# Prompt attention: four transposes alternated with four wide matmuls on TensorE

## What was changed

`score`, `turn` and `values` become generators that stop after each matmul or transpose. In the loop, TensorE skips the separate `turn` and `score` of a step, and at `values` it issues one transpose, then one matmul of the score, and so on: transpose, score, transpose, score, transpose, values, transpose, values. The matmul with the mask goes out together with the first matmul of its score. The lead-in keeps the old order. The semaphores and their counts are the same; `turned` is raised by the last transpose, as before.

```diff
--- before.py
+++ after.py
@@ -11,6 +11,8 @@
 
 
 
+
+import itertools
 
 import concourse.bass as bass
 from concourse import mybir
@@ -1357,6 +1359,7 @@
                 if c == i // QB:
 
                     pe.matmul(o[:, x1 - x0 - P:x1 - x0], ident_r[:], mask_r[:], start=False, stop=False)
+                yield
                 pe.matmul(o[:, 0:x1 - x0], q, kX[e][:, x0:x1], start=False, stop=True).then_inc(S["scored"], 1)
 
             def turn(j, idx):
@@ -1367,7 +1370,9 @@
                 wait_past(pe, S["lo_ready"], n + 1 - bank_reuse(idx))
                 for q in range(diag_of(idx), QB):
                     last = pe.transpose(ps_t[turn_bank(idx)][:, P * q:P * q + P], probs[b][:, q, P * kt:P * kt + P], ident[:])
-                last.then_inc(S["turned"], 1)
+                    if q == QB - 1:
+                        last.then_inc(S["turned"], 1)
+                    yield
 
             def values(j, idx):
                 n, head = number(j, idx), idx // SLOTS
@@ -1382,17 +1387,32 @@
                 a, o = P * diag_of(idx), ps_o[blk % 2]
                 final = kt == QB * (b + 1) - 1
                 pe.matmul(o[:, a:], v[e][:, kt, :], pT_hi[idx % 4][:, a:], start=(kt == 0), stop=False)
+                yield
                 pe.matmul(o[:, a:], v[e][:, kt, :], pT_lo[idx % 4][:, a:], start=False, stop=final).then_inc(S["valued"], 1)
+
+            def alternate(*parts):
+
+                for _ in itertools.zip_longest(*parts):
+                    pass
+
+            def chain(*parts):
+                for part in parts:
+                    yield from part
+                    yield
 
             def step(j, last, what, n, g):
                 if what == "prepare":
                     prepare(j, n, g)
                 elif what == "score":
-                    score(j, n)
+                    alternate(score(j, n))
                 elif what == "turn":
-                    turn(j, n)
+                    alternate(turn(j, n))
                 elif what == "values":
-                    values(j, n)
+
+                    end = PAIR if last else PAIR + SLOTS
+                    parts = [score(j, n + LEAD)] if n + LEAD < end else []
+                    others = [turn(j, n + AHEAD)] if n + AHEAD < end else []
+                    alternate(*others, chain(*parts, values(j, n)))
                 elif what == "inverse_turn":
                     m = block_no(j, n)
                     pe.wait_ge(S["inv2_ready"], m + 1)
@@ -1412,7 +1432,8 @@
 
             def body(j, last):
                 for what, n, g in attention_steps(j, last):
-                    step(j, last, what, n, g)
+                    if what not in ("turn", "score"):
+                        step(j, last, what, n, g)
             pe.wait_ge(S["consts"], 2 * QB + 1)
             pe.wait_ge(S["ready"], 4)
             for what, n, g in lead_in():
```

## What the kernel has to compute

```python
def fox_block(q, k, v, fq, fk, q_pos, k_pos):
    s = jnp.einsum('bqhd,bkhd->bhqk', q, k, preferred_element_type=jnp.float32) * (HEAD_DIM ** -0.5)
    s = s + jnp.swapaxes(fq, 1, 2)[..., :, None] - jnp.swapaxes(fk, 1, 2)[..., None, :]
    mask = (k_pos[None, :] <= q_pos[:, None])[None, None]
    p = jax.nn.softmax(jnp.where(mask, s, -jnp.inf), axis=-1)
    return jnp.einsum('bhqk,bkhd->bqhd', p.astype(v.dtype), v)
```

## Baseline

| | |
|---|---|
| time, median of 3 | 3524.69 us (3519.19 to 3528.65) |
| span of the profiled execution | 3511.3 us (its own device time is not listed beside the three timed ones) |
| prompt attention, first to last transpose | 742 to 1429 us |
| busy in it: TensorE, its weight loads, VectorE, ScalarE | 661, 553, 583, 569 us of 687 |
| granted TensorE clock in it | 0.98 of full speed |

### One profiled run, no edit

The page is one execution under the profiler, slowest core; times in us unless marked ns, Lnnn a source line. Parts: engine busy times, 40 slices in busy tenths (PEclk is TensorE's granted clock), DMA queues, the critical chain, the costliest instruction groups (busy, mean ns, idle before and its releaser), DMA issues. The chain is left out here.

```text
span 3511.3 us, 61012 instructions
## 1 busy us (share of the span) xinstructions
PE 3187.4 (91%) x22604; PEld 2932.6 (84%) x22604; DVE 1989.2 (57%) x3345; ACT 1445.7 (41%) x2433; POOL 268.0 (8%) x273
## 2 busy tenths in 40 slices
PE   4999997589999999786895999999999999999997
PEld 2999997168877788554785999999999999999997
DVE  4656663568887789443563445454445445454443
ACT  2344442068877788333232323323232322323231
POOL 0000001011111111110000000020002000020001
PEclk7999998689999999898997999999999999999999
DMA  5566565844343431696777322252223322242221
GB/s 189 200 224 239 204 226 172 283 106 118 82 117 82 116 82 35 200 327 216 201 224 234 104 84 84 86 183 87 86 90 138 131 84 84 93 176 94 85 84 38
DMA packets 350295, 499.23 MB, mean 142 GB/s; under 512 B 24944, under 2 KB 282488, under 8 KB 343481
## 3 DMA queue, kind: packets, MB, share of 16 engines
q1 hardware_dynamic: 338253, 453.81, 41.3%
q0 software_dynamic: 11904, 43.79, 3.4%
HBM read 377.14 MB, written 107.95 MB: 138 GB/s over the span
## 5 line engine op out<-in xcount | busy, mean ns | idle before, releaser
L2272 PE MATMUL c_psu<-c_hT,c_up_hi 128*128 128x272 f32 x4096 | 682.7, 289 | 29.3 <-DVE c_up_lo L2194 19.8
L2272 PEld LDWEIGHTS c_psu<-c_hT,c_up_hi 128*128 128x128 f32 x4096 | 582.8, 189 | 30.5 <-DVE c_up_lo L2194 20.2
L2214 DVE TENSOR_TENSOR c_ffT<-c_ffT,c_psd 128x544 f32<-128x544 f32 x512 | 369.4, 721 | 398.3 <-PE c_psd L2289 392.0
L2154 ACT ACTIVATE c_relu<-c_psu 128x544 f32<-128x544 f32 x128 | 80.0, 625 | 997.3 <-PE c_psu L2272 997.3
L2289 PE MATMUL c_psd<-c_a_hi,c_dn_hi 128*128 128x272 f32 x2048 | 423.7, 288 | 3.6 <-DVE c_ffT L2214 3.6
L2272 PE MATMUL c_psu<-c_hT,c_up_lo 128*128 128x272 f32 x2048 | 425.6, 289 | 0.0
L2289 PE MATMUL c_psd<-c_a_hi,c_dn_lo 128*128 128x272 f32 x2048 | 423.9, 288 | 0.0
L2289 PE MATMUL c_psd<-c_a_lo,c_dn_hi 128*128 128x272 f32 x2048 | 422.2, 288 | 0.0
L632 PE MATMUL p_psm<-p_whi,p_hT_hi 128*128 128x384 f32 (+1 forms) x952 | 323.4, 340 | 16.8 <-DVE p_wlo L525 9.9
L2289 PEld LDWEIGHTS c_psd<-c_a_hi,c_dn_hi 128*128 128x128 f32 x2048 | 322.0, 188 | 4.5 <-DVE c_ffT L2214 3.4
L2289 PEld LDWEIGHTS c_psd<-c_a_lo,c_dn_hi 128*128 128x128 f32 x2048 | 321.9, 189 | 0.0
(11 more groups left out here) (234 smaller groups left out, 5206.8 us busy)
## 6 DMA issues: line engine op xcount, KB each, us to landing
c_up_raw<-in_w_up_dram SPq DMA_DIRECT2D x64, 1024.0 KB, 5.5
c_dn_raw<-in_w_down_dram SPq DMA_DIRECT2D x64, 1024.0 KB, 4.7
p_raw<-in_w_in_dram SPq DMA_DIRECT2D x24, 1536.0 KB, 7.2
s_krows<-in_cache_k_dram SPq DMA_DIRECT2D x16, 1536.0 KB, 6.7
s_vrows<-in_cache_v_dram POOLq DMA_DIRECT2D x16, 1536.0 KB, 7.6
o_wm<-in_w_mod_dram SPq DMA_DIRECT2D x16, 1024.0 KB, 6.9
q_split<-p_split SPq DMA_DIRECT2D x34, 384.0 KB, 2.3
k_split<-p_split SPq DMA_DIRECT2D x34, 384.0 KB, 2.4
```

What stands on the lines that cost most here:

```text
L2154: act.activation(r[:, g, :].rearrange("p (h n) -> p h n", h=2), ps_u[g][:, :, 0:HW], ACT.Relu).then_inc(relu_done, 1)
L2214: dve.tensor_tensor(out, out, ps_d[d % 2][:, :, 0:HW], ALU.add).then_inc(dn_free, 1)
L2272: last = pe.matmul(ps_u[g][:, half, 0:HW], w[p][:, k, f], x[:, k, half * HW:(half + 1) * HW], start=(k == 0 and j == 0), stop=(k == KT - 1 ...
```

## On the chip

The kernel now needs 0.55% more time.

| | before | after |
|---|---|---|
| median of 4 | 3524.9 us | 3542.03 us |
| range | 3519.19 to 3528.65 | 3538.08 to 3550.03 |
| ratio, 95% interval | | 1.0055 (1.0040 to 1.0071) |

What follows compares the result with a forecast made beforehand. The prediction took TensorE's issue in the prompt attention as the bound, its full step unchanged at 1.36 us. Half of 0.69 us of lateness in each of 12 heads added 4 us: 3528 us, range 3505 to 3560.

Steps and rivals of the forecast that it cites:

- first mechanism: Prompt attention: the last transpose signals ScalarE 0.69 us later, mostly hidden, but shows where TensorE waits for ScalarE's copy.
- Nothing is removed from the path: TensorE in prompt attention: a full step costs 1.36 us before and alternated, with only one weight load ahead.
- What moves is the signal to ScalarE: Prompt attention: a step's last transpose ends at 1.13 us, not 0.44, so ScalarE's copy can start 0.69 us later.
- Half of 0.69 us, once in each of 12 heads, 4 us: TensorE's waits for ScalarE's copy, about once a head: half the added lateness shows there, 4 us in all.
- The slower end: ScalarE's queue shifts: one in four of 480 steps waits half of 0.69 us, 41 us, giving 3566 us; slower 0.36.
- the likeliest case: Prompt attention: TensorE's step time unchanged, late ScalarE copies add 4 us over 12 heads, giving 3528 us; same 0.46.

## Looking back

### Why the prediction was right in its first mechanism, lacked a second, and was short in its size

The kernel became 17 us slower (3542.03 against 3524.9 us, ratio 1.0055, 1.0040 to 1.0071); the prediction gave 3528 us, 3505 to 3560. The main cause is that the alternated order gives its signals at worse moments. ScalarE gets the turned column 0.69 us later in a full step and so hands back late the one PSUM bank through which TensorE turns the next heads' rows and spreads the divisors (the shared bank). And TensorE asks for the PSUM bank of the scores 0.33 us earlier in the step, when VectorE, running late, is still reading it. Together they cost 2.2 us in the median head (56.1 to 58.3 us), 22 us over the stage in the profiled executions. Alternation itself costs at most 0.2 us a head: with the shared bank's work put off to the middle of the next step in both orders, and the values ahead of the scores in the alternated one, the median head took 56.1 us alternated and 55.9 us in the old order.

- **"Nothing is removed from the path."** Right. The prediction held that a wide matmul costs 0.23 us and a transpose 0.11 us in any order, since only one weight load stands ahead. In the kernel after, a transpose and a wide matmul took 0.34 us together and a full step 1.37 us, as before. The Trainium skill, "TensorE: Matmul & The Clock Gate", section "Step-by-step: what each phase is for", says that loads for a background weight buffer are pulled ahead of running matmuls; the trace agrees as far as one load (it starts at 1070.65 us, with the transpose ahead of it, and no second one does).
- **"What moves is the signal to ScalarE", and TensorE will wait for ScalarE's copies.** Right. ScalarE's idle time before its copies of turned columns rose from 46 to 78 us over the same 320 steps. When the column comes, an exponential (1.15 us in the step looked at) and the copy out of the shared bank, of the next head's queries or of the divisors, stand behind it, and TensorE then waited for that copy before it could write the shared bank again. Three of a head's 40 steps grew by it, by 0.62, 0.42 and 0.44 us. The Trainium skill, "TensorE: Matmul & The Clock Gate", section "Architectural detail: the array is 16× 32×32, not 1× 128×128", has ScalarE and VectorE as strict first in, first out; the trace agrees: in one such step the copy's data was there by 1217.0 us, and the copy started at 1217.99, behind the exponential.
- **Half of 0.69 us, once in each of 12 heads, 4 us.** This is the term that was mis-sized: the three steps grew by 1.48 us in the median head, about 15 us in all (0.62 us in 11 heads, 0.42 and 0.44 in 10). The prediction had counted the one wait that the trace before showed, for the copy of the divisors; there the delay came through almost whole, 0.62 us. The two for the next heads' queries lay just under the surface. Before, TensorE wrote the shared bank again 0.31 and 0.28 us (medians) after the copy out of it had ended; in the kernel after it did so 0.05 us after. So 0.26 and 0.23 us of the 0.69 were free, and 0.43 and 0.46 us were left to wait, where 0.42 and 0.44 were measured. With the last transpose only 0.23 us late (two transposes, one score matmul, two transposes) 0.08 us remained at both, and neither step grew.
- **The score bank, missing from the sum.** The prediction followed the transposes and not what else the new order moved. The first score matmul went from 0.44 to 0.11 us into the step, and VectorE, which waits for ScalarE in its turn (idle 54 in place of 23 us before its subtraction), was not through with the bank: 57 waits of TensorE's loads, 13.6 us, where there had been one. Four steps grew by it, by 0.33, 0.17, 0.14 and 0.08 us. Before, the bank had been free there for 0.42, 0.66, 0.83 and 0.92 us (medians) when the load for the score began, so 0.33 us earlier it would still have been free; in the kernel after, VectorE released it 0.38 to 0.85 us later in the step. By these numbers it took both. With the values ahead of the scores the waits fell to 0.6 us and a head from 58.3 to 57.3 us.
- **The two parts make up the loss, but the runs give no price for each alone.** With the values ahead of the scores and the shared bank's work put off, and every transpose still alternated, the kernel took 3519.52 us against 3523.27 (ratio 0.9985), as did the old order with the shared bank's work put off alike (0.9984). With that work put off alone, and the scores first as in the change, a head fell from 58.3 to 57.2 us, of which the old order gains 0.2 (56.1 to 55.9). But in device time the alternated order then still lay 17 us above the old one with the same delay (3533.8 and 3516.9 us), and TensorE's waits for the score bank had grown from 13.6 to 23.2 us: part of what the one wait gave back, the other took. And with no alternation, the four transposes in one block as late as in the change and the scores first, the kernel took 3557.86 us against 3521.62.
- **The slower end, one step in four waiting 0.35 us, 41 us.** That was the right kind of event: seven of 40 steps grew, by 0.31 us in the mean, and the stage by 22 us. The outcome, 17 us, lay between this and the 4 us of the likeliest case. The range held because it gave this way some room (whose own 3566 us lay above the 3560 at which the range ended), and not because the sum was right.

Open: the earlier demand for the score bank was not moved alone, with punctual transposes; that it would have cost nothing at those four steps is read off the trace before. That VectorE is late because ScalarE is, is argued from its waits and not shown: with the values ahead of the scores, and the transposes as late as in the change, VectorE waited 18.6 us for ScalarE's copies in place of 49.0.

### What to carry to other kernels

If the time of each matmul is the larger of its own stream and the next one's weight load, and all loads are of one size, as the steps of 1.36 and 1.37 us here suggest, reordering a busy TensorE moves no time on TensorE; ask instead when each signal is now given and when each buffer is now asked for, and follow both through the in-order queues behind them. Slack is used up step by step: 0.23 us of delay cost no time here and 0.69 us did. Before pricing a delay, look for waits that are nearly there (a bank handed back just in time), not only those that the trace already shows: where the copy out of the bank came later by the delay, delay less spare time gave the growth of two steps to within 0.02 us. Spare time alone does not tell where it shows: four more steps with 0.35 to 0.57 us to spare did not grow, since the copy there kept its distance to TensorE (0.31 to 0.58 us after).

### What was not expected of the hardware

The transposes' lateness costs through another engine's order more than through its own data: three PSUM banks of turned columns absorbed the 0.69 us; the transposes' waits for them hardly grew (13.9 to 16.4 us over the stage). In the old order with the shared bank's work put off, VectorE waited 72 us for ScalarE's copies, where it had waited 11, and the kernel was still 5 us faster than before (3516.9 against 3521.62 us): here the idle time of an engine behind TensorE told little until TensorE itself waited.
